# A two-layer decoder step on eight cores: x of the first step in f32 on SyncE's queue, first columns in halves of the contraction

## The chip, the cores and the metric

The kernel runs on the 8 cores of one Trainium2 chip. The cores don't talk to each other: each has one prompt sequence of 2048 positions and 16 of the 128 sample rows. The metric is the device time in microseconds of the slowest core. The profile shown is one execution, read on the slowest of its cores, core 7.

## The reference

Each of two layers takes one large projection of x, mixes it in three branches, gates and merges them, and ends with a feed-forward part; both residual sums are followed by a layer norm. Cut to what matters:

```python
proj = x @ w_in                      # (T, 9216): u | v | B | C | xb | xc | gates
ha = u * (tril(W_s) @ LN(v) + b)     # chunks of 128 positions, 4 head groups
hb = B * conv3(C * xb)               # depthwise, causal
d  = mean_w(xc) - xc                 # trailing means over 2, 4, 8, 16 positions, by group of 256 columns
hc = (d @ w_pool_g) * pool_scale
merged = sum_i sigmoid(gate_i) * (branch_i @ w_proj_i)
h   = LN(alpha * x + merged @ w_o)
out = LN(alpha * h + relu(h @ w_ff1)**2 @ w_ff2)
```

Prompt rows start with empty buffers; sample rows continue from a state of the convolution and of the pooling. D_MODEL is 1024, the feed-forward width 4096. Besides the outputs, new states and the normalised v of the samples are returned.

## The kernel before, in words

A core makes four steps k = 0 to 3: two layers by two halves of the sequence (1024 positions each); the steps 0 and 2 also carry the 16 samples, so they have 1040 columns. All matmuls are in bf16 and accumulate in the eight 2 KB banks of `ps`. `T` (128 x 8 x 1040, bf16) holds the transposed x of the step, block kc of 128 rows of the contraction after block; weights pass through `ring`, ten slots of 512 KB, in an order written out by hand. Each of the five engines has its program written out in order, with a wait where it uses something of another.

The queues. GpSimd issues all the weight loads, which turn f32 into bf16 on the way. SyncE (SP) issues what needs no such change. On both, an issue behind a wait waits too. In step 0, GpSimd first issues for each kc a block of x into `T` and the row block kc of 512 columns of w_in for the pooling input xc (`first_chunk`, L426: columns 4 to 7 of the eight groups of 128, called c), then four loads with the other 512 columns (`second_chunk`, L432), then eight row blocks of the weights of v (L463 to 466), the weights of u, and so on. SP first loads `ident`; then it waits for the last of the second chunks (L1646) and loads the mask, the column vectors, `early` (factors of the first 16 positions of each pooling window) and the layer's constants.

Step 0 on TensorE: `pool_input(0)` (L598) makes xc. `by_chunk` (L576) takes the groups c = 7, 6, 5, 4, two blocks of 512 positions each, in all eight banks at once, kc after kc as the chunks land, then c = 3 and 2 in four banks; then come the 16 sample columns of these six, and c = 1 and 0 in three blocks. `first_values` (L616) makes v for three tiles of 128 positions at once, kc after kc, in six banks. The other v tiles follow one by one (`v_tile`), each in two banks. A tile's banks come free when ScalarE has normalised it (L885), for which VectorE first takes the statistics (L1143, L1146) and the scale. Then u (`w_stationary`) and the spatial product (`spatial`, L674) alternate, the product one item behind u. Then come the merges of branch 0 and 2, the convolution, the merge of branch 1, w_o, the two norms and the feed-forward part.

VectorE in step 0: it waits for `ident`, clears some tiles and casts `ident` (L1124 to 1129), clears the halo of the pooling, does the pooling of c = 7, 6 and 5 (`pool_chunk`; for c = 7 and 6 a copy, four window sums at L1286, the factors `early` at L1294, and the difference at L1298), then the masked spatial weights (L1180, L1183), then the statistics of v. The pooling of c = 4 to 0 is done in twelve steps (`POOL_LATE_0`), one behind each of the first twelve of 24 products of the merge of branch 0 (L1212); the pooling of the samples, with the sums over their state (`pool_samples`, L1306), stands behind the fourth. ScalarE copies xc from the banks into `R` (L920).

At the norm behind w_o, ScalarE's row work of the samples (`sample_row`, L860) stands in the steps 0 and 2 behind the loop over seven tiles (L1038 to 1046), ahead of the sums of tile 7.

Of the kernel before, what the change touches and what calls it, by code (L numbers as in the profile page):

```python
# [6 lines left out]
F32 = mybir.dt.float32  # L7
# [25 lines left out]
POOL_LATE_0 = [(4, 0), (4, 1), (4, 2), (4, 3), (3, 0), (3, 1), (3, 2), (2, 0), (2, 1), (2, 2), (1, 0), (0, 0)]  # L33
WT_0 = [(0, 512), (512, 512), (1024, SP_)]
FIRST_C = (7, 6, 5, 4)
SECOND_C = (3, 2)
# [29 lines left out]
def xc_blocks(k, c):  # L66
    return WT_0 if k == 0 and c in FIRST_C + SECOND_C else blocks(k)

# [191 lines left out]
def write_program(known):  # L260
# [91 lines left out]
    xh = B1[:, :].rearrange("p (i d) -> p i d", i=9)  # L352
    Rf = R[:, :, :].rearrange("p i d -> p (i d)")
# [43 lines left out]
    def _(engine):  # L397
# [28 lines left out]
        def first_chunk(kc):  # L426
            rows = slice(kc * 128, (kc + 1) * 128)
            engine.dma_start(out=T[:, kc, 0:NTOK], in_=xT0[rows, 0:NTOK]).then_inc(*landed(f"first_in_{kc}"))  # L428
            engine.dma_start(out=dunit(("wxc0", 0))[:, kc, :], in_=w_in[0, rows, C_XC + 512:C_XC + 1024]).then_inc(  # L429
                *landed(f"first_in_{kc}", ("first", kc),  # L430
                        *([("x in T", 0, i) for i in range(9)] if kc == 7 else [])))

        def second_chunk(h):
            rows = slice(h * 256, (h + 1) * 256)
            engine.dma_start(out=dunit(("wxc0", 1))[:, 2 * h:2 * h + 2, :],
                             in_=w_in[0, rows, C_XC:C_XC + 512].rearrange("(kc p) n -> p kc n", p=128)).then_inc(
                *landed(f"second_in_{h}", ("second", h)))
# [16 lines left out]
        for kc in range(8):  # L454
            first_chunk(kc)
        for h in range(4):
            second_chunk(h)
# [56 lines left out]
    def _(engine):  # L514
# [61 lines left out]
        def by_chunk(cs, half, ready):  # L576
            items = [(c, w) for c in cs for w in range(2)]
            bs = [one(("xc", 0, c, w)) for c, w in items]
            wx = dunit(("wxc0", half))
            for kc in range(8):  # L580
                q.wait_ge(*ready(kc))
                for b, (c, w) in zip(bs, items):
                    t0, n = WT_0[w]
                    ins = engine.matmul(columns(b, 0, n), wx[:, kc, c % 4 * 128:(c % 4 + 1) * 128],
                                        T[:, kc, t0:t0 + n], start=kc == 0, stop=kc == 7)
# [3 lines left out]
        def first_xc(c, w, *ev):  # L589
# [1217 lines left out]
```

## Time and profile before

| | |
|---|---|
| median of three runs | 2439.98 us (2439.26 to 2831.6) |
| the profiled execution | 2440.5 us; its span on core 7 is 2439.0 us, the other cores' 2436.7 to 2438.7 |
| TensorE matmuls | 2407.6 us busy, 99% of the span |
| VectorE | 1315.1 us, 54% |
| ScalarE | 715.7 us, 29% |
| GpSimd (issues of its queue) | 273.0 us, 11% |
| granted clock, mean of a core | 0.997 to 0.998 |
| DMA | 251.54 MB landed, 103 GB/s in the mean |

The span runs from the first to the last instruction. Busy time is the time in which an engine had an instruction of work under way; for TensorE, whose matmuls overlap, it says that the engine was fed, and nothing of its speed. The granted clock is the share of full speed that TensorE was given. A wait is told by what ended it. PE is TensorE, PEld its weight loads, DVE VectorE, ACT ScalarE, POOL GpSimd and SP SyncE; a "q" behind a name is its queue. q0 is GpSimd's DMA queue, q1 SP's. Bytes of a load that rounds are counted as they land, in bf16.

### The profile page before, as it was taken

Reading aid. Unit: us, or ns where it says so; the run is one execution under the profiler, and the core shown is the slowest. Engines: PE = TensorE matmul, PEld = TensorE weight load, DVE = VectorE, ACT = ScalarE, POOL = GpSimd, SP = SyncE. Lnnn points to the kernel's source line nnn. Section 1 sums busy time; section 2 is a strip of 40 time slices with the busy share of each in tenths; the row PEclk is TensorE's granted clock in tenths of the full one; section 3 lists DMA queues with packets and bytes.
Section 4 is the critical chain, followed back from the end, with each engine's and each line's share of the span. In section 5 each row is a group of like instructions: output and inputs, shape, how many; then the busy total and the mean of one; then the engine's idle time right before and its main releaser. Section 6 shows DMA issues by size and latency. Waiting matters only on the chain.

```text
span 2439.0 us, 38308 instructions; the slowest of 8 cores (2436.7 to 2439.0 us)
## 1 busy us (share of the span) xinstructions
PE 2407.6 (99%) x13668; PEld 1280.7 (53%) x13668; DVE 1315.1 (54%) x2252; ACT 715.7 (29%) x1384; POOL 273.0 (11%) x330
## 2 busy tenths in 40 slices
PE   7899999999999999999999999999999999999998
PEld 3566665555444444444456666655554444444443
DVE  3754757444873464733478256474448725555345
ACT  1232326222521121611233223172224212224132
POOL 3011100100011111010011110100001111100100
PEclk9999999999999999999999999999999999999999
DMA  9578875785774686669766869647977557865561
GB/s 148 84 122 108 154 107 64 111 110 80 168 96 74 82 126 86 74 82 135 134 130 98 128 105 147 85 61 91 130 126 131 72 80 94 131 78 70 69 87 69
DMA packets 337881, 251.54 MB, mean 103 GB/s; under 512 B 30992, under 2 KB 322320, under 8 KB 337520
## 3 DMA queue, kind: packets, MB, share of 16 engines
q0 software_dynamic: 289136, 189.68, 62.3%
q1 hardware_dynamic: 48560, 59.42, 10.2%
q8 instruction: 113, 1.85, 0.3%
q14 instruction: 72, 0.59, 0.1%
HBM read 396.79 MB, written 28.34 MB: 174 GB/s over the span
## 4 chain that ended last, share of the span: by engine, by line
PE 94%; DVE 2%; DMA 1%; ACT 1%; issue 1%; POOL 0%; DVEq 0%; SPq 0%; ACTq 0%; POOLq 0%
PE ps L535 93%; DMA ring<-w_in 1%; PE ps L674 1%; DMA early<-c_early 0%; PE ps L545 0%; PE ps L564 0%; DVE stat L1143 0%; ACT T L849 0%; ACT B L885 0%; DVE zbuf L1286 0%; POOL T L428 0%; POOL ring L429 0%; ACT xctm L951 0%; ACT srow L860 0%; DVE win L1286 0%
## 5 line engine op out<-in xcount | busy, mean ns | idle before, releaser
L535 PE MATMUL ps<-T,ring 128*128 128x384 bf16 (+3 forms) x7584 | 1374.1, 337 | 2.9 <-ACT T L849 1.2
L535 PEld LDWEIGHTS ps<-T,ring 128*128 128x128 bf16 x7584 | 734.0, 98 | 577.6 <-issue 6.3
L535 PE MATMUL ps<-ring,B 128*128 128x512 bf16 x2560 | 559.6, 379 | 0.8 <-issue 0.6
L535 PEld LDWEIGHTS ps<-ring,B 128*128 128x128 bf16 x2560 | 248.5, 98 | 299.0 <-issue 6.2
L1472 DVE TENSOR_TENSOR B<-fa,ps 128x512 bf16<-128x512 f32 (+2 forms) x320 | 185.9, 584 | 245.3 <-ACT fa L989 245.0
L989 ACT ACTIVATE fa<-ps 128x512 f32<-128x512 f32 (+2 forms) x320 | 163.1, 513 | 426.8 <-PE ps L535 424.8
L905 ACT ACTIVATE fa<-ps 128x384 f32<-128x384 f32 (+2 forms) x240 | 123.1, 515 | 471.0 <-PE ps L535 352.6
L535 PE MATMUL ps<-B,ring 128*128 128x384 bf16 (+2 forms) x1280 | 246.9, 338 | 0.0
L1221 DVE TENSOR_TENSOR fb<-fa,ps 128x384 f32<-128x384 f32 (+1 forms) x160 | 93.5, 584 | 239.9 <-PE ps L535 239.6
L413 POOL DMA_DIRECT2D ring<-w_in x124 | 109.1, 887 | 706.4 <-PE ps L535 706.0
L535 PEld LDWEIGHTS ps<-B,ring 128*128 128x128 bf16 x1280 | 125.2, 98 | 98.1
L1363 DVE SCALAR_TENSOR_TENSOR fa<-zbuf,pvec_sb,fa 128x384 f32<-128x384 f32 (+2 forms) x160 | 103.2, 645 | 69.8 <-ACT fa L1025 61.4
L1589 DVE TENSOR_TENSOR R<-R,ps 128x1024 f32<-128x1024 f32 x56 | 68.4, 1221 | 120.7 <-PE ps L535 120.7
L535 PE MATMUL ps<-R,ring 128*128 128x512 bf16 (+2 forms) x640 | 123.4, 338 | 0.0
L1212 DVE TENSOR_TENSOR B<-fa,ps 128x384 bf16<-128x384 f32 (+2 forms) x80 | 46.7, 584 | 131.5 <-PE ps L535 131.3
L535 PE MATMUL ps<-ring,T 128*128 128x512 bf16 x464 | 103.9, 385 | 7.4 <-ACT B L885 7.4
L1225 DVE TENSOR_TENSOR B<-B,fb 128x384 bf16<-128x384 bf16 (+1 forms) x160 | 94.2, 589 | 16.7
L1025 ACT ACTIVATE fa<-zbuf,pvec_sb 128x384 f32<-128x384 f32 (+2 forms) x80 | 58.3, 728 | 150.2 <-DVE zbuf L1340 79.0
L413 POOL DMA_DIRECT2D ring<-w_ff x64 | 56.2, 882 | 305.2 <-PE ps L535 304.8
L1450 DVE SCALAR_TENSOR_TENSOR stage<-R,sm,lnbc_sb 128x1024 f32<-128x1024 f32 (+1 forms) x68 | 87.0, 1279 | 5.9 <-ACT sm L945 5.6
L1461 DVE SCALAR_TENSOR_TENSOR R<-stage,sm,lnbc_sb 128x1024 f32<-128x1024 f32 (+1 forms) x67 | 86.0, 1284 | 7.4 <-DVE sm L1459 0.5
L920 ACT ACTIVATE R<-ps 128x512 f32<-128x512 f32 (+3 forms) x80 | 39.5, 523 | 169.9 <-PE ps L535 143.4
(124 smaller groups left out, 1362.4 us busy)
## 6 DMA issues: line engine op xcount, KB each, us to landing
ring<-w_in POOLq DMA_DIRECT2D x124, 512.0 KB, 10.3
ring<-w_ff POOLq DMA_DIRECT2D x64, 512.0 KB, 16.8
ring<-w_ff POOLq DMA_DIRECT2D x32, 1024.0 KB, 11.9
ring<-w_proj_a POOLq DMA_DIRECT2D x16, 512.0 KB, 11.3
ring<-w_pp POOLq DMA_DIRECT2D x16, 512.0 KB, 6.8
R<-x_p SPq DMA_DIRECT2D x16, 512.0 KB, 6.3
ring<-w_proj_b POOLq DMA_DIRECT2D x16, 512.0 KB, 13.1
ring<-w_o POOLq DMA_DIRECT2D x8, 1024.0 KB, 12.7
```

What stands on the lines that cost most here:

```text
L413: engine.dma_start(out=ring[:, s, :, :], in_=src.rearrange("(kc p) n -> p kc n", p=128)).then_inc(*landed(f"weights_in_{s}", ("in", key)))
L535: ins = engine.matmul(out, a, b, start=m == 0, stop=m == n - 1)
L905: engine.activation(out=fa[:, s, 0:n], in_=bank(key, 0, n), func=AF.Sigmoid).then_inc(*up("act_gate", ("sigmoid", k, br, t), ("taken", key)))
L989: engine.activation(out=fa[:, s, 0:n], in_=bank(key, 0, n), func=AF.Relu).then_inc(*up("act_relu", ("relu", k, g, j, w)))
L1025: engine.activation(out=fa[:, s, 0:mm], in_=zbuf[:, zi, 0:mm], func=AF.Identity, bias=pv(l, PV_CB, c), scale=pv(l, PV_CW0, c)).then_inc(*u ...
L1221: engine.tensor_tensor(out=fb[:, f, 0:n], in0=fa[:, s, 0:n], in1=bank(key, 0, n), op=ALU.mult).then_inc(*up("dve_merge", ("gated", k, br, ...
L1225: engine.tensor_tensor(out=mg[:, j, t0:t0 + n], in0=mg[:, j, t0:t0 + n], in1=fb[:, f, 0:n], op=ALU.add).then_inc(*up("dve_merge", *ev))
L1363: engine.scalar_tensor_tensor(out=fa[:, s, 0:m], in0=zbuf[:, zi, tap:tap + m], scalar=pv(l, PV_CW0 + tap, c), in1=fa[:, s, 0:m], op0=ALU.m ...
L1450: engine.scalar_tensor_tensor(out=stage[m, stage_row(key), :], in0=R[m, i, :], scalar=sm[m, s, 2:3], in1=lnbc[m, gi, :], op0=ALU.add, op1= ...
L1461: engine.scalar_tensor_tensor(out=R[m, i, :], in0=stage[m, stage_row(key), :], scalar=sm[m, s, 1:2], in1=lnbc[m, gi + 1, :], op0=ALU.mult, ...
L1472: engine.tensor_tensor(out=out[:, j, t0:t0 + n], in0=fa[:, s, 0:n], in1=bank(key, 0, n), op=ALU.mult).then_inc(*up("dve_square", ("taken", ...
L1589: engine.tensor_tensor(out=R[m, i, :], in0=R[m, i, :], in1=src, op=ALU.add).then_inc(*up("dve_residual", free_rows(key, i), ("added", k, g ...
```

## The change

x of step 0 is loaded by SP in f32, eight transfers of 128 rows by 1040, into views `x32` of `B1` and `B2`, which hold nothing yet, and VectorE rounds each into `T`. SP issues them ahead of `ident`; `early` follows `ident` and is no longer behind the wait for the second chunks. On VectorE the rounding of all eight stands ahead of the wait for `ident`, its cast and all pooling; ScalarE's start now needs only the clearing.

GpSimd issues weights alone, in two parts: for kc = 0 to 3 the columns of c = 0 to 3 (`first`), then for the same kc those of c = 4 to 7 (`second` 0 and 1); then for kc = 4 to 7 those of c = 4 to 7, then those of c = 0 to 3 (`second` 2 and 3).

TensorE has three passes over 512-position blocks. `part_chunks` makes c = 3 to 0 over kc = 0 to 3 in all eight banks. `whole_chunks` makes c = 7 to 4 over all kc in eight banks, each as it comes free. `rest_chunks` makes c = 3 to 0 over kc = 4 to 7. The first halves are copied into `R`, the first block of 512 by ScalarE and the second by VectorE (`first_parts`), and VectorE adds the second halves. Then come the sample columns of all eight c. c = 1 and 0 are now in blocks of 512, 512 and 16 as the others.

On VectorE the chunks 6 and 5 of the pooling move into `POOL_LATE_0`, which has 21 steps; the pooling of the samples stands behind step (4, 3), and the sums over their state become a function of their own, ahead of the merges. In the steps with samples, the spatial product stands two items behind u, and the row work of the samples at w_o stands ahead of the sums of tile 6.

```diff
@@ -30,10 +30,10 @@
 POOL_LATE = [(2, 0), (2, 1), (2, 2), (1, 0), (0, 0)]
-POOL_LATE_0 = [(4, 0), (4, 1), (4, 2), (4, 3), (3, 0), (3, 1), (3, 2), (2, 0), (2, 1), (2, 2), (1, 0), (0, 0)]
+POOL_LATE_0 = [(6, 0), (6, 1), (6, 2), (6, 3), (6, 4), (5, 0), (5, 1), (5, 2), (5, 3), (4, 0), (4, 1), (4, 2), (4, 3), (3, 0), (3, 1), (3, 2), (2, 0), (2, 1), (2, 2), (1, 0), (0, 0)]
 WT_0 = [(0, 512), (512, 512), (1024, SP_)]
-FIRST_C = (7, 6, 5, 4)
-SECOND_C = (3, 2)
+PART_C = (3, 2, 1, 0)
+WHOLE_C = (7, 6, 5, 4)
 V_CHUNKED = 3
@@ -64,7 +64,7 @@
 def xc_blocks(k, c):
-    return WT_0 if k == 0 and c in FIRST_C + SECOND_C else blocks(k)
+    return WT_0 if k == 0 else blocks(k)
@@ -350,6 +350,7 @@
     xh = B1[:, :].rearrange("p (i d) -> p i d", i=9)
+    x32 = [(B1, B2)[kc // 4][:, :].bitcast(F32)[:, kc % 4 * NTOK:(kc % 4 + 1) * NTOK] for kc in range(8)]
     Rf = R[:, :, :].rearrange("p i d -> p (i d)")
@@ -425,15 +426,18 @@
             rows = slice(kc * 128, (kc + 1) * 128)
-            engine.dma_start(out=T[:, kc, 0:NTOK], in_=xT0[rows, 0:NTOK]).then_inc(*landed(f"first_in_{kc}"))
-            engine.dma_start(out=dunit(("wxc0", 0))[:, kc, :], in_=w_in[0, rows, C_XC + 512:C_XC + 1024]).then_inc(
-                *landed(f"first_in_{kc}", ("first", kc),
-                        *([("x in T", 0, i) for i in range(9)] if kc == 7 else [])))
+            half = kc // 4
+            c0 = C_XC + half * 512
+            engine.dma_start(out=dunit(("wxc0", half))[:, kc, :], in_=w_in[0, rows, c0:c0 + 512]).then_inc(
+                *landed(f"first_in_{kc}", ("first", kc)))
         def second_chunk(h):
-            rows = slice(h * 256, (h + 1) * 256)
-            engine.dma_start(out=dunit(("wxc0", 1))[:, 2 * h:2 * h + 2, :],
-                             in_=w_in[0, rows, C_XC:C_XC + 512].rearrange("(kc p) n -> p kc n", p=128)).then_inc(
+            kc = (0, 2, 4, 6)[h]
+            half = 1 if h < 2 else 0
+            c0 = C_XC + half * 512
+            rows = slice(kc * 128, (kc + 2) * 128)
+            engine.dma_start(out=dunit(("wxc0", half))[:, kc:kc + 2, :],
+                             in_=w_in[0, rows, c0:c0 + 512].rearrange("(kc p) n -> p kc n", p=128)).then_inc(
                 *landed(f"second_in_{h}", ("second", h)))
@@ -451,10 +455,11 @@
             C.put(("wxc0", h), 2 * h)
-        for kc in range(8):
-            first_chunk(kc)
-        for h in range(4):
-            second_chunk(h)
+        for part in range(2):
+            for kc in range(4 * part, 4 * part + 4):
+                first_chunk(kc)
+            for h in (2 * part, 2 * part + 1):
+                second_chunk(h)
         for k in range(NSTEP):
@@ -573,37 +578,63 @@
+        def chunk_matmul(b, c, w, kc, start, stop):
+            t0, n = WT_0[w]
+            wx = dunit(("wxc0", 0 if c in PART_C else 1))
+            return engine.matmul(columns(b, 0, n), wx[:, kc, c % 4 * 128:(c % 4 + 1) * 128], T[:, kc, t0:t0 + n],
+                                 start=start, stop=stop)
+
+        def part_chunks():
+            items = [(c, w) for c in PART_C for w in range(2)]
+            bs = []
+            for kc in range(4):
+                q.wait_ge(*at("x rounded", 0, kc))
+                q.wait_ge(*at("first", kc))
+                for m, (c, w) in enumerate(items):
+                    if kc == 0:
+                        bs.append(one(("xc part", c, w)))
+                    ins = chunk_matmul(bs[m], c, w, kc, kc == 0, kc == 3)
+                    if kc == 3:
+                        ins.then_inc(*up("pe_xc", ("xc part", c, w)))
+
+        def whole_chunks():
+            items = [(c, w) for c in WHOLE_C for w in range(2)]
+            bs = []
             for kc in range(8):
...
+                q.wait_ge(*at("x rounded", 0, kc))
+                q.wait_ge(*(at("second", kc // 2) if kc < 4 else at("first", kc)))
+                for m, (c, w) in enumerate(items):
+                    if kc == 0:
+                        bs.append(one(("xc", 0, c, w)))
+                    ins = chunk_matmul(bs[m], c, w, kc, kc == 0, kc == 7)
                     if kc == 7:
...
+        def rest_chunks():
+            items = [(c, w) for c in PART_C for w in range(2)]
+            bs = []
+            for h in (2, 3):
+                q.wait_ge(*at("second", h))
+                for m, (c, w) in enumerate(items):
+                    if h == 2:
+                        bs.append(one(("xc", 0, c, w)))
+                    for kc in (2 * h, 2 * h + 1):
+                        ins = chunk_matmul(bs[m], c, w, kc, kc == 4, kc == 7)
+                    if h == 3:
+                        ins.then_inc(*up("pe_xc", ("xc", 0, c, w)))
...
             if k == 0:
...
+                part_chunks()
+                whole_chunks()
+                rest_chunks()
+                for c in WHOLE_C + PART_C:
+                    key = ("xc", 0, c, 2)
+                    b = one(key)
+                    for kc in range(8):
+                        ins = chunk_matmul(b, c, 2, kc, kc == 0, kc == 7)
+                    ev = [("used", ("wxc0", 1))] if c == WHOLE_C[-1] else [("used", ("wxc0", 0))] if c == PART_C[-1] else []
+                    ins.then_inc(*up("pe_xc", key, *ev))
                 return
@@ -764,7 +795,8 @@
             items = [(c, w) for c in range(8) for w in range(nw)]
-            for t in range(len(items) + 1):
+            lag = 2 if has_samples(k) else 1
+            for t in range(len(items) + lag):
                 if t == 2 and has_samples(k):
@@ -772,8 +804,8 @@
                     w_stationary(("u", k, c, w), ("wu", k, c // 2), c % 2, from_T, k, w, "pe_u", *ev)
-                if t >= 1:
-                    spatial(k, *items[t - 1])
+                if t >= lag:
+                    spatial(k, *items[t - lag])
@@ -922,14 +954,16 @@
             if k == 0:
-                for c in FIRST_C + SECOND_C:
+                for c in PART_C:
+                    key = ("xc part", c, 0)
+                    q.wait_ge(*at(*key))
+                    engine.activation(out=xc(c, 0, 512), in_=bank(key, 0, 512), func=AF.Copy).then_inc(
+                        *up("act_xc", ("taken", key), ("xc part in R", c, 0)))
+                for c in WHOLE_C:
                     for w in range(2):
                         pool_out(0, c, w)
-                for c in FIRST_C + SECOND_C:
+                for c in WHOLE_C + PART_C:
                     pool_out(0, c, 2)
-                for c in (1, 0):
-                    for w in range(3):
-                        pool_out(0, c, w)
                 return
@@ -1038,12 +1072,13 @@
                     h_turned(k, i - 3)
+                if i == 6 and has_samples(k):
+                    sample_row(("wos", k, NT128))
                 norm_sums(k, 0, i)
...
             if has_samples(k):
-                sample_row(("wos", k, NT128))
                 norm_sums(k, 0, 7)
@@ -1121,12 +1156,16 @@
         zrows = Rotor(3)
-        q.wait_ge(*at("ident"))
         engine.memset(ones[:, :], 1.0)
...
         engine.memset(epsd[:, :], float(D) * LN_EPS)
-        engine.memset(zsf[:, :, :], 0.0)
-        engine.tensor_copy(out=identb[:, :], in_=ident[:, :]).then_inc(*up("dve_setup", ("setup",)))
+        engine.memset(zsf[:, :, :], 0.0).then_inc(*up("dve_setup", ("setup",)))
+        for kc in range(8):
+            q.wait_ge(*at("x landed", kc))
+            engine.tensor_copy(out=T[:, kc, 0:NTOK], in_=x32[kc]).then_inc(
+                *up("dve_first_x", ("x rounded", 0, kc), *([("x in T", 0, i) for i in range(9)] if kc == 7 else [])))
+        q.wait_ge(*at("ident"))
+        engine.tensor_copy(out=identb[:, :], in_=ident[:, :]).then_inc(*up("dve_setup", ("identb",)))
@@ -1214,7 +1253,7 @@
                         pool_step(k, *late[t])
-                    if k == 0 and t == 3:
+                    if k == 0 and late[t:t + 1] == [(4, 3)]:
                         pool_samples(0)
@@ -1250,6 +1289,22 @@
                 engine.tensor_copy(out=halo, in_=zsf[:, :, ROW_XC:ROW_XC + HALO]).then_inc(*up("dve_pool", ("halo", k)))
+
+        def first_parts():
+            for c in PART_C:
+                key = ("xc part", c, 1)
+                q.wait_ge(*at(*key))
+                engine.tensor_copy(out=xc(c, 512, 1024), in_=bank(key, 0, 512)).then_inc(
+                    *up("dve_xc", ("taken", key), ("xc part in R", c, 1)))
+            for c in PART_C:
+                for w in range(2):
+                    t0, n = WT_0[w]
+                    key = ("xc", 0, c, w)
+                    q.wait_ge(*at("xc part in R", c, w))
+                    q.wait_ge(*at(*key))
+                    engine.tensor_tensor(out=xc(c, t0, t0 + n), in0=xc(c, t0, t0 + n), in1=bank(key, 0, n),
+                                         op=ALU.add).then_inc(
+                        *up("dve_xc", ("taken", key), ("xc in R", 0, c, w)))
@@ -1303,7 +1358,7 @@
-        def pool_samples(k):
+        def pool_state_sums(k):
             st = pool_state(("spool", k))
@@ -1311,6 +1366,8 @@
                     *up("dve_pool_state", ("state summed", k), *([("used", ("spool", k))] if g == 3 else [])))
+
+        def pool_samples(k):
             q.wait_ge(*at("state summed", k))
@@ -1477,9 +1534,8 @@
                 pool_halo(0)
+                first_parts()
                 pool_chunk(0, 7)
-                pool_chunk(0, 6)
-                pool_chunk(0, 5)
                 masks(0)
@@ -1521,6 +1577,7 @@
                 pool_weights(0)
+                pool_state_sums(0)
             else:
@@ -1528,6 +1585,7 @@
                 if has_samples(k):
+                    pool_state_sums(k)
                     pool_samples(k)
@@ -1638,7 +1696,12 @@
+        for kc in range(8):
+            engine.dma_start(out=x32[kc], in_=xT0[kc * 128:(kc + 1) * 128, :]).then_inc(
+                *landed(f"first_x_in_{kc}", ("x landed", kc)))
         engine.dma_start(out=ident[:, :], in_=c_ident).then_inc(*landed("ident_in", ("ident",)))
+        engine.dma_start(out=early[:, :, :], in_=c_early.rearrange("p (g t) -> p g t", g=4)).then_inc(
+            *landed("early_in", ("pool early",)))
         for k in range(NSTEP):
@@ -1646,8 +1709,6 @@
                 engine.dma_start(out=pvec[:, :], in_=pvec_d).then_inc(*landed("pvec_in", ("pvec",)))
-                engine.dma_start(out=early[:, :, :], in_=c_early.rearrange("p (g t) -> p g t", g=4)).then_inc(
-                    *landed("early_in", ("pool early",)))
                 layer_loads(0)
```

## Rows read from the trace of the kernel before

**Rows 1.** TensorE's waits, whole span: line, what ended them, us, times, longest

```profile
PE ps L584 <- DMA ring<-w_in: 11.6, 6, 8.5
PE ps L535 <- ACT B L885: 7.4, 1, 7.4
PE ps L535 <- ACT T L849: 1.2, 2, 0.6
...
PE ps L674 <- ACT B L885: 0.5, 2, 0.3
```

**Rows 2.** TensorE in order of time: start, us, line, tiles, count, wait before

```profile
8.53 8.20 PE L584 MATMUL ps<-T,ring 128*128 128x512 bf16 x24 [8.53 <-DMA ring<-w_in]
...
30.13 7.07 PE L584 MATMUL ps<-T,ring 128*128 128x512 bf16 x32 [0.90 <-ACT R L920]
37.04 8.54 PE L535 MATMUL ps<-T,ring 128*128 128x16 bf16 x96
45.42 10.52 PE L623 MATMUL ps<-ring,T 128*128 128x512 bf16 x48
55.78 3.62 PE L535 MATMUL ps<-ring,T 128*128 128x512 bf16 x16
66.81 6.05 PE L535 MATMUL ps<-ring,T 128*128 128x512 bf16 x16 [7.41 <-ACT B L885]
...
85.00 2.76 PE L535 MATMUL ps<-T,ring 128*128 128x384 bf16 x16
```

**Rows 3.** Windows: length, busy time and count of each engine, granted clock, DMA, GB/s

```profile
61.70:66.80 5.10, 0.00 (x0) 0.03 (x1) 4.69 (x12) 1.79 (x3) 0.00 (x0) 0.50 0.61 129
66.80:71.80 5.00, 4.99 (x12) 1.73 (x13) 2.69 (x9) 3.00 (x4) 0.00 (x0) 0.50 0.00 0
```

**Rows 4.** VectorE and ScalarE in order of time, columns as in rows 2

```profile
46.19 0.18 DVE L1294 TENSOR_TENSOR win<-win,early 128x16 f32<-128x16 f32 x1 [11.85 <-DMA early<-c_early]
...
47.94 0.17 DVE L1267 COPY zsf<-R 128x16 f32<-128x16 f32 x1 [0.24 <-DVE R L1298]
...
55.12 0.17 DVE L1267 COPY zsf<-R 128x16 f32<-128x16 f32 x1 [0.24 <-DVE R L1298]
...
61.60 0.43 DVE L1183 CAST WsT<-stage 128x512 bf16<-128x512 f32 x1
61.94 1.29 DVE L1143 BATCH_NORM_STATS2 stat<-ps 128x6 f32<-128x512 f32 x2
...
65.46 1.21 ACT L885 ACTIVATE B<-ps,sm 128x1024 bf16<-128x1024 f32 x1
...
125.97 0.55 DVE L1212 TENSOR_TENSOR B<-fa,ps 128x384 bf16<-128x384 f32 x1 [0.83 <-PE ps L535]
```

**Rows 5.** Issues in order of time, then landings: SP, POOL, T, lnbc, last layer load

```profile
1.06 0.40 SPq L1641 DMA_DIRECT2D ident<-c_ident  x1
...
9.02 0.65 POOL L428 DMA_DIRECT2D T<-xT  x1
...
34.42 0.34 SPq L1647 DMA_DIRECT2D maskt<-c_mask  x1
...
DMA to landing us min/median/max: 6.0/11.3/16.5
...
lnbc_sb<-lnbc SPq DMA_DIRECT2D x1, 512.0 KB, 4.7
...
bs_sb<-bs SPq DMA_DIRECT2D x1, 2.0 KB, 15.2
```

**Rows 6.** DMA in stretches: both queues 40 to 48, all 15 to 25, SP 250 to 252

```profile
q0 software_dynamic: 620, 0.91, 76.0%
q1 hardware_dynamic: 626, 0.55, 31.1%
...
DMA packets 1160, 1.59 MB, mean 159 GB/s; under 512 B 129, under 2 KB 656, under 8 KB 1160
...
q1 hardware_dynamic: 169, 0.64, 84.0%
```

More of the change, by code:

```diff
@@ L574, in values @@
             return [dunit(("wv", k, h)) for h in range(2)]
[L576 to L579, printed above, removed]
-            for kc in range(8):
[L581 to L585, printed above, removed]
+        def chunk_matmul(b, c, w, kc, start, stop):
[3 more added lines that the diff above has]
+                                 start=start, stop=stop)
@@ L586, in by_chunk @@
                     if kc == 7:
                         ins.then_inc(*up("pe_xc", ("xc", 0, c, w)))
-        def first_xc(c, w, *ev):
-            t0, n = xc_blocks(0, c)[w]
-            key = ("xc", 0, c, w)
-            b = one(key)
-            wx = dunit(("wxc0", 0 if c in FIRST_C else 1))
-            accumulate(columns(b, 0, n),
-                       [(wx[:, kc, c % 4 * 128:(c % 4 + 1) * 128], T[:, kc, t0:t0 + n]) for kc in range(8)]).then_inc(
-                *up("pe_xc", key, *ev))
+        def rest_chunks():
[10 more added lines that the diff above has]
+                        ins.then_inc(*up("pe_xc", ("xc", 0, c, w)))
@@ L598, in pool_input @@
         def pool_input(k):
             if k == 0:
-                by_chunk(FIRST_C, 0, lambda kc: at("first", kc))
-                by_chunk(SECOND_C, 1, lambda kc: at("second", kc // 2))
-                for c in FIRST_C + SECOND_C:
-                    first_xc(c, 2, *([("used", ("wxc0", 0))] if c == FIRST_C[-1] else []))
-                for c in (1, 0):
-                    for w in range(3):
-                        first_xc(c, w, *([("used", ("wxc0", 1))] if c == 0 and w == 2 else []))
+                part_chunks()
@@ L924, in pool_input @@
             if k == 0:
-                for c in FIRST_C + SECOND_C:
+                for c in PART_C:
[4 more added lines that the diff above has]
+                for c in WHOLE_C:
                     for w in range(2):
                         pool_out(0, c, w)
-                for c in FIRST_C + SECOND_C:
+                for c in WHOLE_C + PART_C:
                     pool_out(0, c, 2)
-                for c in (1, 0):
-                    for w in range(3):
-                        pool_out(0, c, w)
                 return
```

## Prediction

> **What bounds the kernel now.** The table above has TensorE busy for 99% of the span, so only what makes it wait, or run slowly, can be won. The first view to read is therefore the list of TensorE's waits [rows 1]: nearly all of them lie in two places of the first 67 us. For its first matmul and then chunk by chunk it waits for the first transfers (11.6 us), and once for ScalarE's normalised v (7.4 us).
>
> The second view is TensorE in order of time [rows 2]. It starts at 8.53, is fed by transfers until about 29 us, has no wait from 30.13 to the end of the fourth v tile at 59.4, stands until 66.81, and starts on u at 85.00. A 128x512 matmul costs (55.78 - 45.42) / 48 = 0.216 us. The third view, the windows, shows what the stand costs besides: the granted clock is 0.50 in it and in the 5.0 us behind it [rows 3]. That is the level of 1.2 GHz instead of 2.4 GHz, and 5.0 us of it lose 2.5 us of work. So the stall is worth 7.4 + 2.5 = 9.9 us.
>
> The fourth view says why it is there [rows 4]. TensorE needs a pair of banks; v tile 0 leaves them at 65.46 + 1.21 = 66.7, because VectorE takes its statistics only at 61.94. VectorE had stood 11.85 us for the table `early` and then done chunks 6 and 5 of the pooling, 55.12 - 47.94 = 7.2 us each.
>
> **The change, part by part.**
>
> *Table early, chunks 6 and 5 later.* This takes 11.9 + 14.4 us out of VectorE's queue ahead of v and would remove the whole 9.9 us if v came where it comes now. The nine pooling steps that move go into the merge of branch 0. There VectorE does a product of 0.55 us and one pooling step (some 1.2 us, as a chunk's 7.2 us are six), and then idles 0.83 us for TensorE [rows 4], whose item so lasts 2.6 us; the merge has 24 items and 12 steps today. Nine more steps in nine items of 2.6 us fit: zero. Were the items as short as VectorE's share of 1.8 us, nine steps of 1.2 us would cost 11 us. The state sums (four small reductions, issued ahead of the merge instead of within it) go the same way.
>
> *x in f32 through SP.* Bytes read from memory stay the same: 4.26 MB of x and 4.19 MB of weights. What matters is when the last row block of x lands, because VectorE does all eight roundings, then the cast of `ident` and the halo, before it copies the first half-contraction bank out. TensorE has by then done the 32 matmuls of the first half and needs these banks for the second group. So the last block of x, x7, is on the path. Everything ahead of it is not: the 32 matmuls, half of them at the cold clock, end near 19 us even if they begin as late as today.
>
> When does x7 land? Today its transfer is issued at 9.02 and lands 16.5 us later, at 25.5 [rows 5]. With both queues backlogged they pass packets one for one, 620 to 626 [rows 6]; x and the 1024 weight rows of blocks 0 to 3 then go together. That is 4.26 MB plus about 1.9 MB, as SP's queue starts first. Today's mix of x and weights landed at 159 GB/s in bf16, so it was read at 318. Plain f32 rows ran at 0.64 MB in 2 us with 84% of the engines, so at least 320 GB/s [rows 6]. At 320 GB/s the 6.15 MB need 19.2 us. The start is SP's first issue at 1.06 plus the fixed part of an SP transfer: 4.7 us less 0.52 MB at that rate, 3.1 us [rows 5]. This gives 23.4. In the stretch 15 to 25 us there are 129 packets under 512 B beside 504 of 2 KB and over; only x's rows of 1040 elements can leave such ends, about one for four rows. One for one, they let 25% more weight rows pass, 0.5 MB or 1.5 us. I take 24.0, between 22.5 and 25.5.
> The Trainium skill (DMA: Bandwidth & Descriptors, Issuing engines are not separate DMA queues) says that transfers of different issuers run on the same 16 engines and interleave, so that a second issuer saves only issue time. By that rule x7 would land at today's 25.5 and the sum below would end 1.5 us later, near 2438.
>
> Then VectorE: the cast of 128x1040. A cast of 128x512 takes 0.43 us [rows 4], so 0.43 to 0.87, taken as 0.8; wait and cast of `ident`, halo, 0.6; the copy of a 128x512 bank, as one statistics pass over it, 0.65 [rows 4]; hand-overs 0.2. TensorE goes on at 24.0 + 2.3 = 26.3. It has stood some 7 us and so begins at the low level; by the row behind today's stall [rows 3] for 5.0 us, in which 11.6 matmuls fit (the copies of the other three banks are hidden in that). 96 matmuls are left ahead of the samples: 5.0 + 84.4 x 0.216 = 23.2, to 49.5. VectorE's eight adds (8 x 0.7, begun 3 us earlier) hold the last bank of the samples' matmuls until about 52.6. v begins there, against 45.42 today: **7.2 us later**. The extra 32 matmuls less the 32 + 16 of 384 and 272 columns that they replace [rows 2] are in this count.
>
> *v and what follows.* 48 matmuls as today, 10.4, to 63.0, and tile 3, 3.4, to 66.4. VectorE's adds end at 52.3, chunk 7 at 59.5, the masks at 60.9 (their last load is the seventh of SP's issues, some 0.5 us each, behind a wait for the last weight chunk that ends at 34.42 today, and lands in 15.2 us [rows 5]: 53 today and no later then, so it is not what they wait for). v tile 0 is complete near 61.9, and bank to bank today's 66.7 - 61.94 = 4.8 us give 66.7. The stall shrinks to 0.3 us. Nothing drops the clock. The rest, today 85.00 - 66.81 = 18.2 with 2.5 lost to the clock, is 15.7: u begins at 82.4, **2.6 us earlier**.
> What is late next is VectorE, 1.0 us behind the point at which it would hold v up.
>
> *Spatial product two items behind, sample row earlier.* The waits of the spatial product for the last normalised tile are 0.5 us in both sample steps [rows 1]; all of it goes. The waits for ScalarE's turned h are 1.2 us in two [rows 1]; the sample row moves into a stretch where ScalarE idles, and I take 0.8 of it. Bounds: 0 and 1.7 for both together, and against them up to 0.5 for banks that u holds longer.
>
> **Sum** against the profiled execution, 2440.5: 2.6 + 0.5 + 0.8 = 3.9, so 2436.6. The median is 0.5 lower than that execution. Prediction: 2436.5.
>
> **Rivals.**
> - *Rows of x go as two packets each; slower.* A row of x is 4160 bytes and leaves an end. If each took two turns, one for one with the weights, 2048 turns would let all 2048 weight rows pass, and x7 would land with the last of them: today 34.4, with SP's earlier start about 33. TensorE then goes on at 35.3, 9 us later than in my sum, and v starts 16 us later than today. Time 2445.5. It becomes slower than before once x7 lands after 24.0 + 3.9 = 27.9. For it: the short packets in rows 6. Against: they are one for four rows, not one for each.
> The Trainium skill (same page, SWDGE vs HWDGE vs iDMA) gives 4096 B as the preferred upper end of a packet, the boundary at which an engine turns to the next queue; by it a row of 4160 B would be cut.
> - *x runs ahead.* SP's transfers are issued by about 5 us and could be taken ahead of the weights, as POOL's backlog went ahead of SP's today (15.2 us for 2 KB [rows 5]). Against: 620 to 626. x alone needs 13.3 us at 320 GB/s: x7 at 17.5 to 19. The weights of the first half then end near 20.5, TensorE goes on at about 22 with hardly a pause and the full clock: 4.3 + up to 2.5 us more. Time 2430 to 2432.
> - *The early table alone decides.* The banks are handed over without a wait and v starts as today: 9.9 us off, plus 1.3, time 2429. That needs all of x by about 17 us, which the rate hardly allows.
>
> **How the numbers follow.** A difference under 2%, 49 us, is about what a measurement of this kernel can tell from no change. x in even turns 0.53 (2433 to 2441), two packets each 0.20 (2443 to 2448), x ahead 0.19 (2430 to 2433), early table alone 0.04 (2429), something not seen 0.04. The range 2430 to 2446 leaves out the last two, and the far end of the slow case. Faster by over 2% would need five times the whole stall: 0.01. Slower by over 2%: 0.01. Same: 0.98.
>
> **What would show it.** Right: VectorE's last rounding near 24 to 25; a stand of TensorE of about 7 us ahead of its 33rd or 34th matmul, released by VectorE's copy; the granted clock at 0.50 there; v from about 52.6; almost no wait for the normalised v; u from about 82.4. Two packets: last rounding at 33, v at 61.6. x ahead: last rounding below 20, no half clock. Wrong altogether: a new wait behind the merge of branch 0 or for pooled columns, or TensorE waiting on VectorE's statistics as now.

## The result, and the profile after

The kernel after takes 2452.91 us (2452.53 to 2453.89), against 2439.98 before: ratio 1.0055, with a 95% interval of 1.0031 to 1.0079. That is 12.9 us more, and above the 2430 to 2446 of the prediction. In some executions all cores of one die run slower, and the times and medians given here and below leave those executions out. The profiled execution took 2453.89 us. First its cores: the span of each, and the mean granted clock.

```profile
core 3: 2447.7 us, clock 0.998
...
core 5: 2452.4 us, clock 0.997
...
core 7: 2449.1 us, clock 0.998
```

Core 5 is the slowest, 3 us behind the next. Core 7 was the one shown before, so the two kernels are compared on it: 2439.0 became 2449.1, 10.1 more. TensorE's waits on core 7 (line, what ended them, us in total, times, longest):

```profile
PE ps L584 <- DMA ring<-w_in: 14.0, 3, 11.3
PE ps L540 <- DVE B L1574: 6.7, 20, 1.1
PE ps L584 <- DVE R L1297: 2.6, 1, 2.6
...
PE ps L705 <- DVE B L1574: 0.6, 2, 0.3
```

The 7.4 us for the normalised v [rows 1] is gone. In its place are three things: the weights (14.0 us for 11.6), one wait of 2.6 us for VectorE's copies out of the first banks (L1297), and twenty waits for L1574, VectorE's product of u with the spatial product. Nothing of the last kind was forecast. They are short, 0.16 to 1.14 us, and none stands out; only their count does. The list also shows less than was lost, as idle time that short is not always listed: at 106.34 a u starts 0.43 us after the spatial product before it, where 0.17 is usual in the kernel before, and no wait stands there. TensorE in order of time on core 7 (start, us, line, tiles, count, wait before) shows where they lie:

```profile
11.26 3.57 PE L584 MATMUL ps<-T,ring 128*128 128x512 bf16 x8 [11.26 <-DMA ring<-w_in]
...
23.85 0.58 PE L584 MATMUL ps<-T,ring 128*128 128x512 bf16 x1 [2.62 <-DMA ring<-w_in]
26.99 23.64 PE L584 MATMUL ps<-T,ring 128*128 128x512 bf16 x143 [2.56 <-DVE R L1297]
...
52.24 10.52 PE L654 MATMUL ps<-ring,T 128*128 128x512 bf16 x48 [0.41 <-ACT R L952]
...
66.66 3.61 PE L540 MATMUL ps<-ring,T 128*128 128x512 bf16 x16 [0.45 <-ACT B L917]
...
82.41 2.76 PE L540 MATMUL ps<-T,ring 128*128 128x384 bf16 x16
...
104.98 1.09 PE L540 MATMUL ps<-T,ring 128*128 128x272 bf16 x8 [0.19 <-DVE B L1574]
...
107.64 0.33 PE L705 MATMUL ps<-WsT,B 128*128 128x128 bf16 x3
107.83 1.46 PE L540 MATMUL ps<-T,ring 128*128 128x384 bf16 x8
109.13 0.28 PE L705 MATMUL ps<-WsT,B 128*128 128x128 bf16 x2
109.57 1.09 PE L540 MATMUL ps<-T,ring 128*128 128x272 bf16 x8 [0.16 <-DVE B L1574]
...
121.85 3.34 PE L540 MATMUL ps<-T,ring 128*128 128x384 bf16 x21 [1.14 <-DVE B L1574]
```

Up to 82.41 the kernel is 2.6 us ahead of [rows 2], as forecast. Then the stage in which u and the spatial product alternate takes 121.85 - 82.41 = 39.4 us; before, the same stage ran from 85.00 to 118.27, 33.3 us. In step 2 it took 39.7 us (1262.79 to 1302.52) for 33.3 (1259.14 to 1292.40). The two cost 12.6 us. TensorE in the kernel before, core 7: three items, then the end of the stage:

```profile
97.20 1.09 PE L535 MATMUL ps<-T,ring 128*128 128x272 bf16 x8
...
101.17 1.09 PE L535 MATMUL ps<-T,ring 128*128 128x272 bf16 x8
...
118.27 3.69 PE L535 MATMUL ps<-T,ring 128*128 128x384 bf16 x24
```

VectorE on core 7 in the kernel after, at the item that starts at 107.83:

```profile
108.08 0.62 DVE L1560 SCALAR_TENSOR_TENSOR fb<-ps,pvec_sb,Bias 128x384 f32<-128x384 f32 x1 [0.39 <-PE ps L705]
108.87 0.56 DVE L1574 TENSOR_TENSOR B<-fb,ps 128x384 bf16<-128x384 f32 x1 [0.17 <-DVE fb L1560]
```

The spatial product ends at 107.64 + 0.33 = 107.97. VectorE takes it at 108.08 and is done with the product at 109.43; TensorE starts the next u at 109.57. So 1.6 us pass between the end of one spatial product and the u that is let in by it. An item, u and a product, lasted 3.97 / 3 = 1.32 us before, on the average of three.

Why does u need it? Every group takes the least recently used of the eight banks, and u and product alternate, so a u gets the bank that u had four items earlier. With the product one item behind, the old u's product is made in the item after it, and two whole items, 2.6 us, are left to VectorE's 1.6. Two behind, a single item is left, and 1.32 us isn't long enough. The 24 items then run at VectorE's hand-over, three items in 4.6 us (104.98 to 109.57) for 3.97. Eight such threes make 5.0 us of the first stage's 6.2, and the wait at its end, 1.14 us, the rest.

### The profile page after: what moved, and what is told of

Its sections match the earlier page's. It is cut to its first block, busy times and chain, and to the rows that moved or that the text cites. A ratio compares the mean times of both kernels' runs of the same rounds, so it can differ in the third digit from the quotient of the medians.

```text
span 2452.4 us, 38371 instructions; the slowest of 8 cores (2447.7 to 2452.4 us)
## 1 busy us (share of the span) xinstructions
PE 2413.7 (98%) x13668; PEld 1281.0 (52%) x13668; DVE 1328.7 (54%) x2272; ACT 714.8 (29%) x1380; POOL 269.7 (11%) x322
## 4 chain that ended last, share of the span: by engine, by line
PE 94%; DVE 2%; issue 1%; ACT 1%; DMA 1%; SPq 0%; DVEq 0%; ACTq 0%
PE ps L540 92%; PE ps L584 1%; DMA ident<-c_ident 1%; PE ps L705 0%; PE ps L654 0%; PE ps L550 0%; DVE fb L1560 0%; PE ps L569 0%; DVE B L1574 0%; DVE stat L1182 0%; ACT T L881 0%; ACT B L917 0%; SPq L1700 0%; ACT xctm L985 0%; ACT fa L1023 0%
## 5 line engine op out<-in xcount | busy, mean ns | idle before, releaser
L540 PE MATMUL ps<-T,ring 128*128 128x512 bf16 (+2 forms) x7488 | 1365.7, 338 | 10.0 <-DVE B L1574 6.7
L540 PEld LDWEIGHTS ps<-R,ring 128*128 128x128 bf16 x640 | 62.6, 98 | 49.1
## 6 DMA issues: line engine op xcount, KB each, us to landing
ring<-w_proj_b POOLq DMA_DIRECT2D x16, 512.0 KB, 13.4
```

The costliest lines, as they stand in the source:

```text
L540: ins = engine.matmul(out, a, b, start=m == 0, stop=m == n - 1)
```

## The experiments

Each ran beside the kernel before on the same chip. The times are medians; the ratio, with its 95% interval, is to before.

**e1: only the distance, taken back.** The kernel after, with the product one item behind u.

```diff
-            lag = 2 if has_samples(k) else 1
+            lag = 1
```

> The changed kernel with the spatial product again one item behind u; all else as changed. Theory banks: with two items between, a bank of u is held for three items plus VectorE's two operations, so u four items later waits; all of the 6.2 and 6.5 us by which the u stages of steps 0 and 2 grew on core 7 goes. u stage 33.3 us again, core 7's span 2449.1 - 12.7 = 2436.4, median of the cores about 2436, slowest core 2437 to 2440 (one core may still lose 2.5 us to the clock ahead of v). Rival, x and VectorE's queue: the u stages are long because VectorE comes late into them from the changed first part; then step 0 keeps most of its 6.2 us and the time is 2446 or more.

Measured: 2440.2 us, ratio 1.0003 [0.9992, 1.0014]. TensorE in order of time, core 7:

```profile
26.90 23.94 PE L584 MATMUL ps<-T,ring 128*128 128x512 bf16 x143 [2.81 <-DVE R L1297]
...
82.62 2.76 PE L540 MATMUL ps<-T,ring 128*128 128x384 bf16 x16
...
115.90 3.69 PE L540 MATMUL ps<-T,ring 128*128 128x384 bf16 x24
```

The stage is back at 33.3 us, and the recurring wait is gone. The whole loss of the change lies in this one line. Core 7 spans 2436.9, five others 2435.4 to 2436.1, but core 6 2437.4 and core 4 2438.6, and the slowest sets the time; that difference is taken up below.

**e2: only the distance, added to the kernel before.**

```diff
-            for t in range(len(items) + 1):
+            lag = 2 if has_samples(k) else 1
+            for t in range(len(items) + lag):
...
-                if t >= 1:
-                    spatial(k, *items[t - 1])
+                if t >= lag:
+                    spatial(k, *items[t - lag])
```

> The kernel before with only the spatial product two items behind u in steps 0 and 2. Theory banks: the same two stages grow by 6 to 6.5 us each without any of the rest of the change: 2440 + 12.5 = 2452.5. Rival, x and VectorE's queue: no more than 1 us either way, 2439 to 2441. As I forecast it blind (0.5 us won): 2439.5.

Measured: 2452.3 us, ratio 1.0054 [1.0034, 1.0074]. TensorE's waits on core 4:

```profile
PE ps L535 <- ACT B L886: 7.8, 3, 7.4
PE ps L535 <- DVE B L1519: 6.3, 20, 1.1
...
PE ps L674 <- DVE B L1519: 0.6, 2, 0.3
```

The stall of [rows 1] is still there, and the same twenty waits stand beside it. On core 7 the stage took 39.4 us (82.87 to 122.31) and, in step 2, 39.6. The cost so depends on nothing else in the change.

**e3: the same distance with banks of its own.** Is it VectorE that is too slow, or the bank that comes back too soon? Here u has five banks and the product three, in the steps with samples; u then gets a bank back five items later, the product three. VectorE's work is the same.

```diff
+            pu = [2 * pairs[0], 2 * pairs[0] + 1, 2 * pairs[1], 2 * pairs[1] + 1, 2 * pairs[2]]
+            ps3 = [2 * pairs[3], 2 * pairs[3] + 1, 2 * pairs[2] + 1]
...
+                    transpose_rows(("xhs", k), stage[:, stage_row(("xhs", k)), :], SP_, bb=[pu[4], ps3[2]])
...
+                                 bb=[pu[t % 5]] if has_samples(k) else None)
-                    spatial(k, *items[t - lag])
+                    spatial(k, *items[t - lag], bb=[ps3[(t - lag) % 3]] if has_samples(k) else None)
```

> The changed kernel with its two items between u and the product, but in these stages u turns through five banks of its own and the product through three, in place of all taking the oldest of eight. VectorE's work and its order are the changed kernel's. Theory banks: u needs its bank back after five items instead of four, the waits go, u stages 33 to 34 us, time as with one item between: 2437 to 2440. Rival, VectorE itself is the bound at two items: the stages stay at 39.5 us, time 2452.

Measured: 2444.0 us, ratio 1.0018 [1.0005, 1.0031]. TensorE in order of time, core 0:

```profile
84.77 2.76 PE L547 MATMUL ps<-T,ring 128*128 128x384 bf16 x16
...
93.20 1.46 PE L547 MATMUL ps<-T,ring 128*128 128x384 bf16 x8 [1.81 <-DVE zsf L1219]
...
94.61 1.09 PE L547 MATMUL ps<-T,ring 128*128 128x272 bf16 x8
...
98.58 1.09 PE L547 MATMUL ps<-T,ring 128*128 128x272 bf16 x8
...
119.82 2.44 PE L547 MATMUL ps<-T,ring 128*128 128x384 bf16 x14
```

From 94.61 three items take 3.97 us again, with no wait to the end. So it was the bank and not VectorE's speed. The time is still above the 2437 to 2440 expected, and the stage takes 35.0 us, for one wait of 1.8 us that my dealing of the banks made: the samples' transposes hold a pair of which one bank was the fifth of u, and VectorE frees it late (L1219). Twice 1.8 us is about the distance to e1, 3.8.

**e4: only the table, in the kernel before.** `early` is issued behind `ident`; the rest is as before.

```diff
         engine.dma_start(out=ident[:, :], in_=c_ident).then_inc(*landed("ident_in", ("ident",)))
+        engine.dma_start(out=early[:, :, :], in_=c_early.rearrange("p (g t) -> p g t", g=4)).then_inc(
+            *landed("early_in", ("pool early",)))
...
-                engine.dma_start(out=early[:, :, :], in_=c_early.rearrange("p (g t) -> p g t", g=4)).then_inc(
-                    *landed("early_in", ("pool early",)))
```

> The kernel before with only the load of the pooling factors moved ahead of the wait for the second chunks. x stays on GpSimd's queue. Theory, the early table alone carries the gain: VectorE does chunks 7, 6 and 5 without the wait of 11.9 us and is at v's statistics when tile 0 is complete near 54.5 (masks at 52 to 54 if the layer loads let them); the stall of 7.4 us and the 2.5 us of half clock go, u starts at 75 to 76 instead of 85.0: 2440 - 9.5 = 2430.5. Rival, the wait only moves to the next late thing (layer loads for the masks, then statistics): 2434 to 2438.

Measured: 2430.7 us, ratio 0.9964 [0.9948, 0.9979]: 8.8 us less in the medians. TensorE on core 7:

```profile
8.00 7.34 PE L584 MATMUL ps<-T,ring 128*128 128x512 bf16 x24 [8.00 <-DMA ring<-w_in]
...
44.02 10.52 PE L623 MATMUL ps<-ring,T 128*128 128x512 bf16 x48
...
58.44 3.61 PE L535 MATMUL ps<-ring,T 128*128 128x512 bf16 x16 [0.45 <-ACT B L885]
```

The wait is 0.45 us where it was 7.41 [rows 2]. From the start of v to the next tile after it, 14.4 us pass for 21.4, and no half clock follows. VectorE was not even late with chunks 6 and 5 left where they are: it waited for TensorE before the first statistics. All of the stall hung on one 32 KB load.

**e8: the table and x on SP's queue.** e4 with x in f32 through SP and VectorE's roundings, but the columns in the old order and no halves.

```diff
-            engine.dma_start(out=T[:, kc, 0:NTOK], in_=xT0[rows, 0:NTOK]).then_inc(*landed(f"first_in_{kc}"))
...
+                q.wait_ge(*at("x rounded", 0, kc))
                 q.wait_ge(*ready(kc))
...
+            engine.tensor_copy(out=T[:, kc, 0:NTOK], in_=x32[kc]).then_inc(
+                *up("dve_first_x", ("x rounded", 0, kc), *([("x in T", 0, i) for i in range(9)] if kc == 7 else [])))
```

> e4_before_early plus x in f32 through SP's queue with VectorE's rounding, and nothing else of the change: order of weights, matmuls, pooling and product are those before. It prices x's route alone. Theory, the route is neither good nor bad and the loss of v's start (45.3 to 52.2) is the order in halves: x7 is rounded near 25.4, weights of chunk 7 land near 24.5, the first group ends about 27.3 against 29.2, the second waits for the last weights at 33.3, v starts near 43.3 to 45: 2428.5 to 2430.7. Rival, the route itself is slow (first matmul at 11 us instead of 8.5): v starts at 48 or later, 2433 to 2436.

Measured: 2431.8 us, ratio 0.9968 [0.9955, 0.9980], 1.1 us above the table alone in the medians, which the intervals don't tell apart; it lies between the two ranges expected. TensorE on core 7:

```profile
11.86 8.67 PE L584 MATMUL ps<-T,ring 128*128 128x512 bf16 x32 [11.86 <-DMA ring<-w_in]
...
45.42 10.52 PE L623 MATMUL ps<-ring,T 128*128 128x512 bf16 x48
```

The first weights land 3.9 us later, since x goes first; TensorE catches that up, and v starts 0.7 us later in the mean over the eight cores (45.05 for 44.37). The route neither won nor lost much.

**e5: ScalarE takes all first-half copies.** The kernel after with one item of distance, and VectorE's four copies of L1297 given to ScalarE, so that the first bank does not wait for the last rounding.

```diff
                 for c in PART_C:
-                    key = ("xc part", c, 0)
+                    for w in range(2):
+                        key = ("xc part", c, w)
...
-            for c in PART_C:
-                key = ("xc part", c, 1)
```

> As e1_lag1 (the changed kernel, one item between u and product), but all eight copies of the first halves out of the banks are ScalarE's, which is idle there; VectorE does none. Theory, the banks wait behind x7 on VectorE: the stand of TensorE ahead of its 34th matmul (2.1 to 3.5 us, released by VectorE) goes, it goes on at 23.9 when the first weights of the second group have landed; with less of a stand less of the half clock at 26 to 34 us: v 3 to 5 us earlier than 52.2, median of the cores 2435.9 - 3 to 5 = 2431 to 2433, slowest core at most 2.6 above. Rival, the weights of the second group or the last roundings are as late as the banks: under 1 us won.

Measured: 2435.2 us, 5.0 us under e1 and 4.5 under the kernel before. (The ratio, 0.9997 [0.9969, 1.0025], is one of means and holds one run of 2466 us; the medians give 0.998.) TensorE goes on at 22.6 to 23.9, not at 26.9: core 0 as the bank is copied, core 7 only when weights land. Its v starts at 46.64 and 49.32. The windows from 20 to 26 of core 0 and of core 7 (length, busy time and count of PE, PEld, DVE, ACT and POOL, granted clock, DMA share, GB/s):

```profile
20.00:26.00 6.00, 3.37 (x16) 1.66 (x17) 1.77 (x4) 2.59 (x6) 0.00 (x0) 1.00 1.07 204
20.00:26.00 6.00, 2.15 (x6) 0.90 (x7) 1.77 (x4) 2.33 (x5) 0.00 (x0) 0.84 1.08 205
```

On cores 0 and 5 the clock held, and the 144 matmuls behind the stand (96 of 512 columns and 48 of 16) take 22.13 us; on the other six it fell part way, and they take 23.7 to 23.8. The length of the stand doesn't sort them: 2.64 and 3.25 us on the first two, 2.00 to 4.14 on the six. With the banks free in time the rework of the first part so costs less, but v is still 2 to 5 us behind the table alone, and the time 4.5 us.

**e7 and e9: the sample row earlier, on e4 and on e8.**

```diff
+                if i == 6 and has_samples(k):
+                    sample_row(("wos", k, NT128))
                 norm_sums(k, 0, i)
...
             if has_samples(k):
-                sample_row(("wos", k, NT128))
```

> e4_before_early plus the earlier sample row of ScalarE in steps 0 and 2, nothing else. From the traces before and after, the stretch of the first norm shrank from 17.74 to 17.47 us: 0.27 us in each of two steps, so 2430.7 - 0.5 = 2430.1. As I forecast it blind: 0.8 us, 2429.9.

Measured: 2430.65 us, ratio 0.9963 [0.9949, 0.9977], with the table alone, the same as without the move. With x on SP's queue too:

> e8_x_sp_alone plus the earlier sample row: the candidate for the fastest of all. By the theory of e8: 0.5 us below it, 2428 to 2430.

Measured: 2431.0 us, ratio 0.9965 [0.9949, 0.9980], for 2431.8 without. The move is worth less than these runs can tell, 0.8 us at most.

**e10: two items behind, with banks that fit.** The table, the sample row and a distance of two, on the kernel before; u's five banks are dealt so that those freed late are needed late, and VectorE's work on the samples' v stands ahead of the first product.

```diff
+            pu = [p0, p0 + 1, p1, p3, p2]
+            ps3 = [p1 + 1, p3 + 1, p2 + 1]
...
-                    if c == 0 and w == 2:
+                    if c == 0 and w == (0 if has_samples(k) else 2):
                         sample_values(k)
```

> e7_early_row with the product two items behind u in steps 0 and 2, five banks for u and three for the product, so dealt out that the pair of the last v tile is needed last, and VectorE's work on the samples' v ahead of the first product instead of the third, so that the pair it frees is back in time. Theory banks: no wait is left in the u stages of 0.4 to 0.5 us per step today (0.3 for a bank of the last v tile, 0.2 for VectorE), 2430.65 - 0.8 = 2429.8. Rival, two items behind u cost even with banks to spare: 2432 or more, as e3_lag2_banks kept 3.6 us of waits.

Measured: 2429.4 us, ratio 0.9959 [0.9943, 0.9975], by three runs. TensorE on core 7:

```profile
74.04 2.76 PE L542 MATMUL ps<-T,ring 128*128 128x384 bf16 x16
...
106.96 3.23 PE L542 MATMUL ps<-T,ring 128*128 128x384 bf16 x20
```

The stage takes 32.9 us, 0.35 under one item of distance. The distance, the dealing of the banks and the earlier work on the samples' v together so give 0.7 us in two steps; which of the three does it no run separates. In the trace it is plain; in the time, 1.2 us under e7, it lies within the interval. This is the fastest kernel of the study, 10 us under the kernel before and 23 under the changed one.

## Why the prediction was wrong

**The step that failed** is "Spatial product two items behind". The forecast was 0.5 us won, between 1.7 won (for this and the sample row together) and "up to 0.5 for banks that u holds longer". It measured 12.6 lost, and e1 and e2, the distance taken out and the distance put in, show that it is this alone. I had named the right cause, the held bank, and did not work it out. It wanted one count (which bank u gets, and how many items earlier it was taken) and one sum from rows that I had: VectorE's product of 0.55 us [rows 4], an op of its kind before it and the hand-overs, against the item. Once the sum goes over the item, the loss recurs through 24 items in each of two steps, so a bound of 0.5 for all of them had no ground. The stage had stood almost without a wait, and so I gave it no budget. With the failed term at its measured size the sum gives 2436.5 + 0.5 + 12.6 = 2449.6, 3.3 under the result.

**The gain in that step was misread too.** The 0.5 us at L674 [rows 1] were taken to be for the last normalised tile's data. But that product, the second (89.83), needs tiles 3 to 5, and what ended its wait was the last tile, 7, leaving its banks (L885, 88.48 + 1.20 = 89.68). With two items between them, it is the fourth u that waits for such a bank (87.24, 0.18 us for L917).

**The other 3 us** are not core 7's. There the forecast without that step was 3.4 us won, and e1's core 7 gained 2.1 (2439.0 to 2436.9), 0.3 of the rest being the sample row; but e1's time is its slowest core's. On core 5 of the kernel after TensorE's v and its first u, and the windows around v:

```profile
53.63 12.18 PE L654 MATMUL ps<-ring,T 128*128 128x512 bf16 x48 [0.41 <-ACT R L952]
...
85.47 2.76 PE L540 MATMUL ps<-T,ring 128*128 128x384 bf16 x16
```

```profile
45.00:53.00 8.00, 7.50 (x88) 4.30 (x87) 5.14 (x10) 2.77 (x11) 0.00 (x0) 1.00 1.18 164
53.00:57.00 4.00, 3.59 (x16) 1.32 (x14) 3.69 (x4) 0.19 (x1) 2.32 (x3) 0.58 0.33 46
57.00:61.00 4.00, 4.00 (x20) 1.88 (x19) 3.60 (x8) 0.00 (x0) 0.00 (x0) 1.00 1.18 115
```

The granted clock falls a second time, to 0.58 over 4 us, most of it at the 1.2 GHz level, and the 48 matmuls take 12.18 us for 10.52. Before it TensorE did the samples' matmuls of 16 columns, with waits of 0.25, 0.25 and 0.41 us. All cores have these waits; in this run core 5 alone lost the clock, in e1 core 4 and one other, in e3 core 0, in e5 none. Core 5 also had the lowest clock from 26 to 34 (0.57; core 7 0.72), and its 143 matmuls behind the stand took 24.84 us for 23.64. That is a correlation; no run separates it, and why one core loses the clock where another keeps it stays open. Core 5 so begins u 3.1 us after core 7 (85.47 for 82.41): 1.7 us by the second fall, 1.2 by the lower clock before it, and 0.2 as it went on later. The forecast "nothing drops the clock" was wrong for this core, by the 1.7 us.

**x through SP: held.** The last rounding started at 24.82 on core 7, forecast 24 to 25. (The terms of the forecast add up to 23.4 + 1.5 = 24.9; it took 24.0 and gave no reason, and the sum was the better number.) TensorE went on at 26.99 for 26.3, released by VectorE's copy as written. v began at 52.24 for 52.6. The roundings took 0.70 us at the median (0.8 taken). The half clock behind the stand cost core 7 less than the 2.5 us forecast: the 143 matmuls took 23.64 us, 1.5 more than the 22.13 that 144 took at full clock in e5. VectorE's end of the chain on core 7:

```profile
24.82 0.70 DVE L1165 CAST T<-B 128x1040 bf16<-128x1040 f32 x1 [2.02 <-DMA B<-xT]
...
26.21 2.41 DVE L1297 COPY R<-ps 128x512 f32<-128x512 f32 x4
```

One number was off: the stand ahead of the banks was to be some 7 us and was 5.2, in two parts, 2.62 for weights and 2.56 for the bank, as the first matmul came at 11.26 and not at 8.5. For the queues, the stretches 5 to 7 and 15 to 20 on core 7 (queue: packets, MB, share of the engines):

```profile
q1 hardware_dynamic: 88, 0.32, 75.5%
q0 software_dynamic: 17, 0.02, 18.0%
...
q1 hardware_dynamic: 303, 1.13, 65.2%
q0 software_dynamic: 297, 0.28, 40.6%
```

Early on x goes ahead. SP's issues began at 1.06 us and GpSimd's at 1.56, and up to 5 us only SP's queue moved; no run shows why. Later they pass one for one, 303 to 297, as in [rows 6]. So neither rival about x came: no last rounding at 33 and none below 20. The Trainium skill (DMA: Bandwidth & Descriptors, Issuing engines are not separate DMA queues) says that issuers share the same 16 engines and interleave, so that a second issuer saves issue time only. The runs agree: e8, with x on SP's queue, took 1.1 us more than e4, the table alone. By the Trainium skill's preferred upper end of 4096 B for a packet (same page, SWDGE vs HWDGE vs iDMA) the rows of 4160 B would have cost two turns. The trace shows that they did not: the last rounding came at 24.8, and SP's 303 packets of 1.13 MB held 3.7 KB each in the mean.

**The early table: right mechanism, given too little weight.** The stall shrank to 0.45 us (0.3 forecast), and u began at 82.41 (82.4 forecast). The rival "the early table alone decides" had 2429 and a chance of 0.04 as an outcome of the change. As a kernel of its own it measured 2430.7. What the forecast did say, and the runs bear out, is that v comes some 7 us later and so takes back most of these 9 us: it starts 6.8 us later than before (52.24 for 45.42) where the table alone lets it start 1.4 us earlier on this core. As x's route alone cost 1.1 us (e8), the rest lies in the order in halves and what came with it: e1 took 8.4 us more than e8. By e5 5.0 of these go when VectorE's copies of the first halves are given to ScalarE.

**The merge with 21 steps: held.** From the end of the u stage to the same place after the merge, 209.2 us on both kernels (118.27 to 327.50, and 121.85 to 331.07). **The sample row:** 0.8 forecast for the two steps, 0.5 measured: the first norm stretch took 17.74 us before and 17.47 after, that of step 2 17.74 and 17.48. It is less than e7 could tell in the time.

So on core 7: v 6.8 later, stall and half clock 9.4 less, the two u stages 12.6 more, the two norm stretches 0.5 less, and 0.6 more elsewhere: +10.1. In the profiled executions the slowest core adds 3.3, which makes 13.4; the medians are 1.0 and 0.5 us lower than these, which makes 12.9.

## What to carry to other kernels

A deeper pipeline between two engines spends accumulation banks: count how many items later each bank is wanted again, and set the items that are left after the last reader starts against that reader's whole hand-over; when less than that is left, the loss recurs in every item. Where a stage shows no wait, that is a margin to be worked out and not a zero. And a change of several parts is to be priced part by part with the cheapest alone as a rival: here one moved 32 KB load gave 9 us, and the rest of the rework gave them back and more.

## What the runs showed of the hardware

- The granted clock behind a stand differs between cores, and the length of the stand doesn't tell how. After 5.2 to 6.8 us in two parts it was 0.57 to 0.82 from 26 to 34 on the eight cores of the changed kernel; the lowest core had stood 5.7 us (2.81 and 2.87), the one that had stood 6.8 had 0.65. In e5 it held after 3.25 us on one core and fell after 2.00 on another.
- It can fall behind work that has only short waits in it. Matmuls of 16 columns and three waits under 0.5 us came before the second fall to 0.58, on one core of eight or two in the executions profiled.
- While SP issued its 4.3 MB of x (1.06 to 6.6 us), GpSimd's queue moved nothing up to 5 us and 17 packets of 105 from 5 to 7 us, and TensorE's first matmul came 2.7 us later than before; from 7 us on the two moved about equal counts of packets (83 to 91 from 7 to 9 us).
- VectorE's rounding of 128x1040 from f32 to bf16 took 0.70 us in six of eight on core 7, and 0.88 and 0.80 in two. All four of its copies of 128x512 out of the banks took 2.41 us.
